# Asking for the merge's first weights behind the last spectrum instead of inside it

### What is the reference?

```python
px = project(hx, w_in[i])
ox, _ = deltanet(px, lp, rows, GRID_W, ctx_states)   # gated delta rule, (2048, 1024)
yx = hyena(px, lp, rows, GRID_W)                     # two long convolutions by FFT, gated, (2048, 1024)
x = x + gt_x * merge(px, ox, yx, lp)
return rmsnorm(x, final_g)

def merge(p, o_a, o_b, lp):
    y_a = o_a.astype(dt) @ lp['w_pa']
    y_b = o_b.astype(dt) @ lp['w_pb']
    m = jax.nn.sigmoid(p['g_a']) * y_a + jax.nn.sigmoid(p['g_b']) * y_b
    return m @ lp['w_out']
```

### Which lines change?

The request for `w_pa` moves behind the two requests for the delta's output, and waits for the second output of the last step ("O", last, 1) instead of the last turning of its data ("T", last, 15). Both requests stand in one queue of GpSimd. Nothing else differs.

```diff
                 def merge_operands():
                     last = STEPS - 1
-                    ready(pool, "T", last, N2 - 1)
-                    pool.dma_start(tail_w_a(L), T["w_pa"][0].rearrange("(k p) n -> p k n", p=P)).then_inc(L["w_a_in"], 16)
                     ready(pool, "M", last, N2 - 1)
                     for h in range(2):
                         src = T["o"][:, NCTX + h:NCTX + h + 1, :, :, :].rearrange("d a p h t -> p (d a) (h t)")
                         pool.dma_start(tail_o(L)[:, h, :, :], src).then_inc(L["o_in"], 16)
+                    ready(pool, "O", last, 1)
+                    pool.dma_start(tail_w_a(L), T["w_pa"][0].rearrange("(k p) n -> p k n", p=P)).then_inc(L["w_a_in"], 16)
```

### Where does the old version spend its time?

The page is one execution under the profiler, slowest core; times in us unless marked ns, Lnnn a source line. Parts: engine busy times, 40 slices in busy tenths (PEclk is TensorE's granted clock), DMA queues, the critical chain, the costliest instruction groups (busy, mean ns, idle before and its releaser), DMA issues. The chain is left out here.

```text
span 4556.8 us, 70236 instructions
## 1 busy us (share of the span) xinstructions
PE 4337.2 (95%) x27891; PEld 2709.8 (59%) x27891; DVE 2430.1 (53%) x3482; ACT 1283.9 (28%) x2718; POOL 1767.0 (39%) x1487
## 2 busy tenths in 40 slices
PE   5999999999999999999979999999999996999998
PEld 3456544444445544444448888767676764777775
DVE  5555855533456778985126666556666664212221
ACT  4122111111212211111125555565555552000000
POOL 1321333332333344242249999554444442111211
PEclk7999999999999999999989999999999997999999
DMA  6223222232333333234247897455545477322320
GB/s 238 90 78 100 76 83 89 79 105 101 126 114 94 104 102 115 86 104 139 92 141 210 217 285 218 115 212 187 215 173 207 171 255 267 112 74 84 137 74 28
DMA packets 450304, 626.38 MB, mean 137 GB/s; under 512 B 118976, under 2 KB 345224, under 8 KB 435276
## 3 DMA queue, kind: packets, MB, share of 16 engines
q1 hardware_dynamic: 401020, 484.21, 33.0%
q0 software_dynamic: 28560, 113.25, 7.7%
q10 hardware_dynamic: 20416, 24.64, 1.5%
HBM read 404.48 MB, written 217.53 MB: 137 GB/s over the span
## 5 line engine op out<-in xcount | busy, mean ns | idle before, releaser
L1438 PE MATMUL proj_b<-shared_S,proj_tw 128*128 128x512 f32 x1920 | 848.0, 593 | 0.0
L1438 PE MATMUL proj_b<-shared_A,shared_wt 128*128 128x512 f32 x1280 | 590.0, 605 | 32.4 <-issue 26.3
L1438 PEld LDWEIGHTS proj_b<-shared_S,proj_tw 128*128 128x128 f32 x1920 | 360.7, 190 | 432.1 <-issue 431.8
L805 POOL TENSOR_TENSOR proj_tw<-shared_wt 128x512 f32<-128x512 f32 x80 | 113.3, 1417 | 953.1 <-PE proj_b L1438 871.5
L1438 PEld LDWEIGHTS proj_b<-shared_A,shared_wt 128*128 128x128 f32 x1280 | 247.7, 194 | 347.6 <-issue 347.2
L1438 PE MATMUL proj_b<-shared_S,shared_wt 128*128 128x512 f32 x640 | 293.5, 602 | 0.0
L1438 PE MATMUL proj_b<-shared_A,proj_tw 128*128 128x512 f32 x640 | 288.1, 593 | 4.3 <-DVE proj_u L1112 4.3
L2863 PE MATMUL mrg_b<-mrg_w_o,tail_u 128*128 128x512 f32 x512 | 221.8, 594 | 6.7 <-POOL tail_u L2727 4.3
L1010 ACT ACTIVATE proj_v<-proj_b 128x512 f32<-128x512 f32 x80 | 47.8, 597 | 632.4 <-PE proj_b L1438 632.4
L1438 PEld LDWEIGHTS proj_b<-shared_A,proj_tw 128*128 128x128 f32 x640 | 121.4, 190 | 158.6 <-issue 150.1
L1818 DVE SCALAR_TENSOR_TENSOR delta_la<-delta_kkq,delta_sc,delta_wm 128x256 f32<-128x256 f32 (+1 forms) x288 | 121.7, 464 | 176.2 <-PE delta_kkq L1917 176.0
(11 more groups left out here) (325 smaller groups left out, 8592.9 us busy)
## 6 DMA issues: line engine op xcount, KB each, us to landing
shared_wt<-in_w_in_dram POOLq DMA_DIRECT2D x80, 1024.0 KB, 6.0
delta_nv<-scratch_NV SPq DMA_DIRECT2D x144, 256.0 KB, 4.1
delta_kq<-scratch_KQ SPq DMA_DIRECT2D x128, 256.0 KB, 4.3
scratch_bounce_f<-tail_first SPq DMA_DIRECT2D x32, 1024.0 KB, 3.8
tail_yf<-scratch_bounce_f SPq DMA_DIRECT2D x32, 1024.0 KB, 7.2
scratch_bounce_i<-fft_yi SPq DMA_DIRECT2D x64, 512.0 KB, 3.5
fft_second<-scratch_bounce_i SPq DMA_DIRECT2D x32, 1024.0 KB, 8.6
scratch_hy<-proj_tok SPq DMA_DIRECT2D x48, 512.0 KB, 2.6
```

Of the source, the lines that this page charges most:

```text
L805: pool.tensor_tensor(T3, w[:, hi, second], w[:, lo, second], ALU.subtract).then_inc(combined, 1)
L1438: last = pe.matmul(bank[:, :], weights[:, k, :], aa[operand][:, k, :], start=(k == 0), stop=(k == KH - 1))
```

### What were the times without the change?

| what | value |
|---|---|
| median time | 4562.19 us |
| the profiled execution: its own time, its span | 4558.52 us, 4556.8 us |
| TensorE (PE) busy | 4337.2 us, 95% |
| VectorE (DVE), ScalarE (ACT), GpSimd (POOL) busy | 53%, 28%, 39% |
| granted TensorE clock over the span | 0.974 |
| write of one part to `bounce_i` (512 KB), median from issue to landing | 3.5 us |
| turning of the results (line 2527, 32 transposes), from 3830.76 us | 3.72 us |
| store of `yT` issued | 3835.61 us |
| merge's first work on POOL (line 2718) | 3843.61 us |
| merge's first products on PE (line 2845) | 3858.39 us |

### What was expected?

TensorE was taken to set the kernel's time, idling 21.04 us on the read-back of `bounce_i` through full DMA engines. 10.3 us less, perhaps 0.3 us given back, gave 4552 us, range 4547 to 4558 us.

### Did it help?

Change in run time: -0.17%.

| | before | after |
|---|---|---|
| median of 22 runs | 4559.93 us (4555.74 to 4569.37) | 4553.32 us (4544.78 to 4559.49) |
| ratio, 95% interval | | 0.9983 (0.9976 to 0.9989) |
| span of the profiled execution | 4556.8 us | 4551.2 us |

The kernel is faster by 0.17%, 7.8 us by the ratio (0.0017 x 4560), 5 to 11 us by its interval, and 5.6 us between the two profiled spans. The ratio stays short of 0.2%, though its interval (0.11 to 0.24%) takes that value in.

The account below looks back on a forecast made before the run.

Parts of the forecast that it names:

- TensorE idles on a round trip through memory that shares the engines with `w_pa`.: Before the last outputs, TensorE stands idle 21.04 us for the read-back of `bounce_i`, whose writes share DMA engines with `w_pa`.
- 4.19 MB leave the full stretch, 4.19 MB / 409 GB/s = 10.3 us.: Around the last writes of `bounce_i`, DMA is full; taking `w_pa` out lets the reads go 10.3 us earlier.
- The last write, issued near 3794 us, needs 4 to 5 us beside the delta's 2 MB.: Cross-check at the last `bounce_i` write: 3.5 us alone, 4 to 5 us beside the delta's output; reads at about 3798.5 us.
- the first step: At the full DMA stretch before the read-back: moving 4.19 MB at 409 GB/s away saves 10.3 us.
- the first piece lands 4.9 us after the reads go out: At the read-back of `bounce_i`: the first read lands 4.9 us after issue, as before.
- The new request goes out 5 us into the outputs, is hidden and costs at most 1 us.: During the outputs: `w_pa` needs some 10 us on empty engines, is in before the merge, costs at most 1 us.
- The half clock at the start of the outputs stays.: At the start of the outputs: clock stays at half (0.53), as an idle of some 10 us remains long enough.
- The slower side: `w_pa` in the way of the reads, the store or the merge's loads.: From the last three reads to the merge: `w_pa`'s 10.3 us come back once and again in part, about 4568 us; slower 0.03.
- 0.3: Of the 10.3 us saved, perhaps 0.3 us is given back.
- the term of 10.3 us: Ahead of the read-back: 4.19 MB / 409 GB/s, the time by which the reads go out earlier.

### Why was the prediction right in its direction and time, and too large in its gain?

The main cause, outright: asking for `w_pa` 30 us later took it away from beside the last write of `bounce_i`, so the reads that TensorE waits for went out 6.2 us earlier, and TensorE's idle ahead of the last outputs fell from 21.04 to 14.96 us. The kernel took 4553.32 us instead of 4559.93 us (ratio 0.9983, 0.9976 to 0.9989). With the delta's 2 MB moved behind the outputs as well, the idle fell on to 9.75 us and the kernel took 4549.84 us; with only the order changed and `w_pa` still beside the last write, the idle was 22.68 us and the time that of before (ratio 1.0004), although ScalarE's wait for its buffer was gone there too (1.76 us instead of 9.22 us).

- *TensorE idles on a round trip through memory that shares the engines with `w_pa`.* Right, by the two runs just named.
- *4.19 MB leave the full stretch, 4.19 MB / 409 GB/s = 10.3 us.* This step failed, as a term mis-sized: the reads went out only 6.2 us earlier. It took the full windows of before and priced all of `w_pa` by them. `w_pa` was asked for 8 us before TensorE ended its last inverse (3784.59 against 3792.6 us). From 3784 to 3792 us the engines moved 220 and 380 GB/s before and 135 and 131 GB/s after: (600 - 266) GB/s x 4 us = 1.34 MB went through where the rest of the work did not fill the engines. From 3792 to 3796 us, where after the change the delta's output is only starting (287 against 407 GB/s), another 0.48 MB. Left are 4.19 - 1.34 - 0.48 = 2.37 MB, at 409 GB/s 5.8 us. With half of `w_pa` put back in the old place, the idle rose by only 1.1 us (by the same account (2.10 - 1.34 - 0.48) MB / 409 GB/s = 0.7 us), and putting back the other half cost 5.0 us, which bears this out.
- *The last write, issued near 3794 us, needs 4 to 5 us beside the delta's 2 MB.* Wrong: issued at 3794.2 us, it let the reads go at 3802.95 us, 8.8 us later. This was the check that should have caught the first step, and it priced the 2 MB at 0.5 to 1.5 us with no row behind that (4 to 5 us against 3.5 us alone): from 3791.9 to 3802 us the engines moved 2.10 MB for GpSimd and 1.04 MB of the last two writes, and 3.14 MB / 409 GB/s is already 7.7 us. Without the delta's output beside it the whole way from the last inverse products to the reads is 5.82 us instead of 11.08 us, so the 2 MB cost 5.3 us. That the first piece lands 4.9 us after the reads go out was right (4.97 us).
- *The new request goes out 5 us into the outputs, is hidden and costs at most 1 us.* Right but for the start, 6.8 us into them (3814.71 against 3807.92 us): the read-back had ended before its first bytes (172 GB/s at 3814 to 3815 us and none in the next), it was in by 3828 us, and the way from the turning of the results to the merge's first products is the same, 27.61 and 27.63 us.
- *The half clock at the start of the outputs stays.* Right in kind; its length changed, which lengthened the outputs by 1.27 us and shortened the merge's start by 1.03 us.
- *The slower side: `w_pa` in the way of the reads, the store or the merge's loads.* It did not come.
- The forecast was 4552 us, measured 4553.32 us, inside 4547 to 4558 us. Part of that closeness is the base: it subtracted 10.0 us (10.3 less 0.3) from 4562.19 us, the median of 3 runs; over 22 runs before is 4559.93 us, and from there the same sum gives 4549.9 us, 3.4 us too low. The gain was 6.6 us by the medians. So the closeness of the time is in part luck. The chance of 0.64 for faster by over 0.2% hung on the term of 10.3 us; the outcome lies within 0.2%.

### What carries over to other kernels?

A prefetch that runs beside a round trip through memory can cost TensorE most of its transfer time, even where no buffer is shared: look at what is queued when the last write of the round trip is issued, and put the prefetch behind the reads. Price the move by the bytes that stand in the way from then on, not by all its bytes: subtract what the windows just before could still take. Look at the packet sizes too: where the queues take turns by packets, as below, a last write in packets of 1 KB moves at a fifth of the engines' rate beside packets of 4 KB. A wait that vanishes may only have moved; reordering the two requests took ScalarE's wait of 9.2 us on a write away and won no time.

### What did the runs show of the hardware?

**Queues shared the engines by packets, not by bytes.** With only the order of the two requests changed, both queues had work over the whole of 3796 to 3800 us (queue, kind, packets, MB, share of 16 engines):

```profile
q0 software_dynamic: 334, 1.33, 81.2%
q1 hardware_dynamic: 334, 0.33, 23.1%
```

GpSimd's (q0) and SyncE's (q1) moved as many packets, of 4 KB and 1 KB, so SyncE's had a fifth of the bytes; over 3790 to 3805 us it was 1267 packets with 5.06 MB and 1056 with 1.05 MB. The write of 512 KB landed 14.5 us after its issue there, and 3.5 us after it where it ran alone (with both of GpSimd's requests behind the outputs). The Trainium skill, "DMA: Bandwidth & Descriptors", section "Queues, rings and completion order", says that each engine goes round robin between queues with work, a packet at a time. The equal counts agree; whether its packet is what the profile counts as one, no run here shows.

**The start at the half clock differed from trace to trace.** These are the windows of 4 us (stretch, length, busy time by engine, granted clock, DMA share, GB/s) in which the outputs leave 0.50 (1.2 GHz) for 1.00 (2.4 GHz), the first of the kernel before, the second of the changed kernel, the third of the kernel with the delta's output moved too:

```profile
3816.00:3820.00 4.00, 4.00 (x18) 3.50 (x17) 2.42 (x4) 0.00 (x0) 0.00 (x0) 0.91 1.01 426
```

```profile
3812.00:3816.00 4.00, 4.00 (x17) 3.39 (x16) 2.58 (x4) 0.00 (x0) 0.90 (x1) 0.81 0.62 258
```

```profile
3812.00:3816.00 4.00, 4.00 (x20) 3.53 (x19) 2.77 (x4) 0.00 (x0) 1.31 (x2) 0.97 0.92 387
```

A share of 0.81 is 1.5 us more at the half clock ((1.00 - 0.81) / 0.50 x 4 us), so the clock rose 5.6 us after the outputs began at 3807.92 us; a share of 0.97 is 0.2 us, 3.0 us after 3809.19 us; before, 0.91 is 0.7 us, 3.0 us after 3813.67 us. The 2.6 us more at the half clock after the change are 1.3 us of work, the +1.27 us of the outputs. The merge's first products left it in these windows, before and after the change:

```profile
3864.00:3868.00 4.00, 4.00 (x19) 3.41 (x19) 0.00 (x0) 0.00 (x0) 0.00 (x0) 0.93 1.02 410
```

```profile
3856.00:3860.00 4.00, 4.00 (x15) 3.32 (x15) 0.00 (x0) 0.00 (x0) 0.00 (x0) 0.76 1.03 410
```

That is 6.2 us after they began at 3858.39 us and 4.0 us after 3853.89 us, 2.1 us less at the half clock, which is 1.07 us of work, the -1.03 us of the merge's start.

The outputs took 16.85 us after the change and 15.55 us with the delta's output moved too, after idles of 14.96 and 9.75 us; in the kernels before, with the order changed and with half put back, 15.58, 16.41 and 15.97 us, after idles of 21.04, 22.68 and 16.07 us. So the loss did not follow the length of the idle, and the outputs of two single profiles differ by up to 1.3 us from it. The Trainium skill, "TensorE: Matmul & The Clock Gate", section "What's actually happening", says that the same kernel shows different numbers of slow products from run to run. These traces fit that but do not show it, since each is of another kernel.
